# V of four heads at once, by row, in a gated-conv and stick-breaking layer on eight cores

## The edit

V is computed for four heads at once, with tiles of 128 tokens of x stationary and the split weights of four heads streaming 512 columns: eight tiles per group of heads, in parts of three, three and two tiles, placed at heads 0, 3 and 4 in the order of work. One VectorE operation per tile scales by the token's inverse root (turned once to a column per tile, "R") and adds the bias (a tile loaded by DMA). The 32 short tokens (sample and meta) are a product of plain f32 per head, the eight chunks of the contraction in four column groups of TensorE ("vs"), which VectorE adds up. The ring has six slots, K one buffer, gate blocks stand in another order, ScalarE issues the stores of K, and the core's own rows are loaded a second time for the last sum.

```diff
-SLOTS = 8
+SLOTS = 6
+AT_K0, BESIDE_V0 = [("vs", j) for j in range(GROUP)] + [("g_s", 0)], [("z_s", 0)]
+LAST = [[("g_s", 1)],
+        [("g_s", 2), ("g_c", 0), ("g_s", 3), ("co", 0)],
+        [("g_s", 5), ("g_c", 1), ("g_s", 6), ("co", 1)],
+        [("g_c", 2)],
+        [("co", 2)],
+        [("g_c", 3), ("co", 3), ("g_c", 4), ("co", 4)],
+        [("g_c", 5), ("co", 5), ("g_c", 6), ("co", 6)],
+        [("g_c", 7), ("co", 7)]]
+V_TILES = {"a": (1, 2, 3), "b": (4, 5, 6), "c": (7, 8)}
+V_IN_HEAD = {0: ["0c"], 3: ["1a"], 4: ["1b", "1c"]}
+V_SPLITS = {1: [4], 2: [5, 6], 3: [7]}
 def gates_between(h):
-    return [("g_c", 0)] if h == 0 else [("z_s", h)]
+    return [("vs", j) for j in V_SPLITS.get(h, [])] + ([("z_s", h)] if h else [])
...
+        self.stream += self.own[:first_kv] + [("k", 0), ("v", 0)] + self.own[first_kv:] + [("v", j) for j in range(1, GROUP)]
+        self.stream += [("g_s", 0), ("k", 1)] + BESIDE_V0
...
 def used(eng, item):
             if name in "kv":
-                eng.wait_ge(kv_lo, plan.kv.index(item) + 1)
+                eng.wait_ge(w_lo[name], i + 1)
+                if name == "v":
+                    block_full(eng, ("vs", i))
...
 # SyncE
+                    if item == ("g_s", 0):
+                        sp.dma_start(v_bias[:, :], d["b_v"][0]).then_inc(bias_in, 16)
...
 # TensorE
+                def values(part):
+                    g, key = int(part[0]), "V" + part
+                    group_free(pe, key)
+                    pe.wait_ge(w_lo["v"], GROUP * (g + 1))
+                    three = (xh, wvh), (xl, wvh), (xh, wvl)
+                    for n, t in enumerate(V_TILES[part[1]]):
+                        o, (a, e) = group(key)[:, n * BANK:(n + 1) * BANK], key_cols(t)
+                        for k in range(KC):
+                            for m, (left, right) in enumerate(three):
+                                mm = pe.matmul(o, left[:, k, a:e], right[:, k, :, :], start=k == m == 0,
+                                               stop=k == KC - 1 and m == 2)
+                        mm.then_inc(full, 1)
+                def values_of_samples(h):
+                    key = ("vs", h)
+                    bank_free(key)
...
+                    for i in range(KC // GROUP):
+                        for j in range(GROUP):
+                            k = GROUP * i + j
+                            mm = pe.matmul(own_block(key)[j * FIRST:(j + 1) * FIRST, 0:HD], xs[:, k, :],
+                                           raw(("v", h))[:, k * P:(k + 1) * P], start=i == 0, stop=i == 1,
+                                           skip_group_check=True)
...
-                keys_or_values("K0", 0)
-                gates(GATES_AT_K0)
+                keys(0)
+                turn_tiles("R", rx)
+                gates(AT_K0)
                 key_mean(0)
-                keys_or_values("V0", 1)
-                gates(GATES_AT_V0[:2])
-                turn_v(0)
-                gates(GATES_AT_V0[2:])
+                values("0a")
+                gates(BESIDE_V0)
+                values("0b")
                 for h in range(HEADS):
...
                         gates(gates_between(h))
                         key_mean(h + 1)
-                        keys_or_values(f"V{h + 1}", 2 * h + 3)
-                        gates(gates_last(h))
+                        for part in V_IN_HEAD.get(h, []):
+                            values(part)
+                        if h == GROUP - 1:
+                            weigh(h)
+                        gates(LAST[h])
...
 # VectorE
+                def values(part, n):
...
+                    dve.scalar_tensor_tensor(out=v[:, at_slot(t), :, :].rearrange("p j e -> p (j e)"),
+                                             in0=group(key)[:, n * BANK:(n + 1) * BANK],
+                                             scalar=r_col[:, at_slot(t):at_slot(t) + 1], in1=v_bias[:, :], op0=ALU.mult,
+                                             op1=ALU.add).then_inc(...)
+                def values_of_samples(h):
+                    key, small, cols = ("vs", h), v_small[0:FIRST, h, :], slice(h % GROUP * HD, (h % GROUP + 1) * HD)
+                    block_full(dve, key)
...
+                    if h % GROUP == 0:
+                        dve.wait_ge(bias_in, 16 * (h // GROUP + 1))
+                    dve.tensor_copy(small, own_block(key)[0:FIRST, 0:HD]).then_inc(v_small_sum, 1)
+                    for j in range(1, GROUP):
+                        dve.wait_ge(v_small_sum, (GROUP - 1) * h + j)
+                        dve.tensor_tensor(small, own_block(key)[j * FIRST:(j + 1) * FIRST, 0:HD], small, ALU.add
+                                          ).then_inc(v_small_sum if j + 1 < GROUP else block_out(key), 1)
+                    block_read(dve, key)
+                    dve.scalar_tensor_tensor(out=small, in0=small, scalar=r_col[0:FIRST, KT - 1:KT], in1=v_bias[0:FIRST, cols],
+                                             op0=ALU.mult, op1=ALU.add).then_inc(v_small_ok, 1)
...
                 scale_keys(0)
                 square_parts(0)
-                keys(0, GATES_AT_K0)
+                rstd_by_row()
+                gates(AT_K0)
+                keys(0, ([], []))
...
                         copy_a(h)
-                        keys(h + 1, gates_between(h))
+                        beside = [] if h in V_IN_HEAD else LAST[h][:2]
+                        of_samples = [b for b in gates_between(h) if b[0] == "vs"]
+                        gates(of_samples)
+                        keys(h + 1, (gates_between(h)[len(of_samples):], beside))
```

More of the change, by code:

```diff
@@ L111, in __init__ @@
             self.add_own(("C", i), ("h", i), ("B", i), ("z_c", i))
-        for key, pieces in [("own_x", 1), ("q", PIECES), ("x", 1), ("K0", PIECES), ("ss0", 0), ("V0", PIECES), ("VT0", 1)]:
+        for key, pieces in [("own_x", 1), ("q", PIECES), ("x", 1), ("K0", PIECES), ("R", 1), ("ss0", 0),
+                            ("V0a", PIECES), ("V0b", PIECES)]:
             self.use(key, pieces)
         first_kv = self.own.index(("B", KC - 1))
-        self.add_own(*GATES_AT_K0, *GATES_AT_V0)
-        self.stream += self.own[:first_kv] + self.kv[0:2] + self.own[first_kv:]
+        self.stream += self.own[:first_kv] + [("k", 0), ("v", 0)] + self.own[first_kv:] + [("v", j) for j in range(1, GROUP)]
+        self.stream += [("g_s", 0), ("k", 1)] + BESIDE_V0
+        self.add_own(*AT_K0, *BESIDE_V0)
         for h in range(HEADS):
-            before = len(self.own)
             items = []
@@ L128, in __init__ @@
                 self.use(f"ss{h + 1}", 0)
-                self.use(f"V{h + 1}", PIECES)
-                items += self.kv[2 * h + 2:2 * h + 4]
+            for part in V_IN_HEAD.get(h, []):
+                self.use("V" + part, len(V_TILES[part[1]]))
             if h in SAMPLE_HEADS:
                 self.use(f"AS{SAMPLE_HEADS[h]}", 1)
[L133 to L137, removed]
+            items += gates_first(h) + [("v", j) for j in V_SPLITS.get(h, [])]
+            items += [b for b in gates_between(h) if b[0] != "vs"]
+            items += [("k", h + 2)] * (h + 2 < HEADS) + LAST[h]
+            if h == GROUP - 1:
+                self.add_own(*gates_first(h), *gates_between(h), ("pv", h), *LAST[h])
+            else:
+                self.add_own(*gates_first(h), *gates_between(h), *LAST[h], ("pv", h))
             if h in SAMPLE_HEADS:
@@ L192, in build @@
         m1, gs = sb("m_of_conv", [P, KC, OW]), sb("gate_s", [P, KC, OW])
-        small = [sb(f"small{n}", [P, XO]) for n in range(4)]
-        sig, gate, tap, c_sb = small
+        sig, gate = (sb(name, [P, XO]) for name in ("sigmoid_z", "gate_c"))
+        with ExitStack() as of_conv:
+            tap, c_sb = (sb(name, [P, XO], at=of_conv) for name in ("taps", "c"))
+        xs, _ = sb("x_of_samples", [P, KC, FIRST]), sb("unused", [P, 44])
+        with ExitStack() as late:
+            xr_late = sb("own_x_again", [P, KC, OW], at=late)
         xh, xl = sb("x_hi", [P, KC, WIDE], F32R), sb("x_lo", [P, KC, WIDE], F32R)
         w = sb("w_ring", [P, SLOTS, KC * P])
-        wh, wl = sb("w_kv_hi", [P, 2, KC, P], F32R), sb("w_kv_lo", [P, 2, KC, P], F32R)
-        k_small, v_small = sb("k_samples", [P, HEADS, FIRST]), sb("v_samples", [FIRST, HEADS, HD])
+        wkh, wkl = sb("w_k_hi", [P, KC, P], F32R), sb("w_k_lo", [P, KC, P], F32R)
+        with ExitStack() as early:
+            xr = sb("own_x", [P, KC, XO], at=early)
+        wvh, wvl = sb("w_v_hi", [P, KC, GROUP, HD], F32R), sb("w_v_lo", [P, KC, GROUP, HD], F32R)
+        k_small, v_small = sb("k_samples", [P, HEADS, FIRST]), sb("v_samples", [P, HEADS, HD])
+        v_bias, r_col = sb("v_bias", [P, GROUP * HD]), sb("x_rstd_by_row", [P, KT])
         with ExitStack() as norm:
@@ L236, in build @@
         q_sq, q_read, q_ok = sem("q_sq"), sem("q_mean_part_read"), sem("q_ok")
[L237 removed]
+        w_hi, w_lo = {x_: sem(f"w_{x_}_hi_ok") for x_ in "kv"}, {x_: sem(f"w_{x_}_lo_ok") for x_ in "kv"}
```

(176 more changed lines are left out.)

142 lines of the change are left out of this document (78 added, 64 removed).

## The program it belongs to

```python
def in_projection(x, ...):
    xn = rmsnorm(x, norm_g)
    p = jnp.einsum('btd,de->bte', xn, w_in) + b_in
    b_c, c_c, h_c, z_c, q, k, v, z_s, g_c, g_s = jnp.split(p, SPLIT_OFFSETS, axis=-1)
    q, k = per-head rmsnorm of q, k       # 8 heads x 128
...
y_c = silu(z_c) * (B * causal_depthwise_conv3(C * h))
A[t,s] = beta[t,s] * prod_{s<j<t} (1 - beta[t,j]);  beta = sigmoid(q.k / sqrt(128))
y_s = silu(z_s) * sum_s A[t,s] v_s
m = sigmoid(g_c) * (y_c W_co) + sigmoid(g_s) * (y_s W_so);  y = x + m W_o
# also returned: k and v of all rows, the last conv inputs
```

## The kernel as it stood

| | us |
|---|---|
| three runs: median (lowest, highest) | 443.72 (442.63, 447.59) |
| the profiled execution: time / span of its slowest core | 442.95 / 441.1 |
| TensorE busy | 425.3 (96%) |
| VectorE busy | 246.2 (56%) |
| ScalarE busy | 174.1 (39%) |
| one inner head, 205.4 to 240.8: TensorE busy / VectorE / ScalarE | 35.40 / 21.93 / 16.26 of 35.40 |

### Its profile

The page is one execution under the profiler, slowest core; times in us unless marked ns, Lnnn a source line. Parts: engine busy times, 40 slices in busy tenths (PEclk is TensorE's granted clock), DMA queues, the critical chain, the costliest instruction groups (busy, mean ns, idle before and its releaser), DMA issues.

```text
span 441.1 us, 7602 instructions; the slowest of 8 cores (438.1 to 441.1 us)
## 1 busy us (share of the span) xinstructions
PE 425.3 (96%) x3118; PEld 417.6 (95%) x3118; DVE 246.2 (56%) x470; ACT 174.1 (39%) x292; POOL 7.4 (2%) x32
## 2 busy tenths in 40 slices
PE   1998999989999999999999999999999999999997
PEld 1998999989999999999999999999999999998997
DVE  2635642896746666476475485557548456553221
ACT  2143257434543733633543353463345345231000
POOL 4000000000000000000000000000000000000000
PEclk9999999999999999999999999999999999999999
DMA  7999999975106005303501613630731161156981
GB/s 204 327 323 330 316 319 324 293 214 192 48 7 206 39 7 120 126 7 79 168 6 23 224 48 97 184 115 2 188 111 50 54 198 49 37 169 182 313 258 41
DMA packets 21538, 66.12 MB, mean 150 GB/s; under 512 B 2528, under 2 KB 5856, under 8 KB 21504
## 3 DMA queue, kind: packets, MB, share of 16 engines
q1 hardware_dynamic: 21504, 65.64, 48.1%
HBM read 63.71 MB, written 1.92 MB: 149 GB/s over the span
## 4 chain that ended last, share of the span: by engine, by line
PE 91%; DMA 5%; DVE 2%; issue 1%; ACT 1%; SPq 0%; DVEq 0%; ACTq 0%
PE own_bank L434 35%; PE group L496 14%; PE group L498 14%; PE group L497 14%; PE own_bank L551 4%; PE group L517 4%; DMA w_ring<-in_w_z_c 3%; DMA own_x<-in_x_own 1%; PE group L538 1%; PE group L509 1%; PE group L508 1%; PE group L539 1%; PE group L537 1%; PE group L597 0%; PE group L569 0%
## 5 line engine op out<-in xcount | busy, mean ns | idle before, releaser
L434 PE MATMUL own_bank<-own_x_normed,w_ring 128*128 128x144 f32 (+1 forms) x992 | 127.2, 286 | 3.1 <-ACT small L694 1.1
L434 PEld LDWEIGHTS own_bank<-own_x_normed,w_ring 128*128 128x128 f32 x992 | 124.0, 189 | 4.3 <-issue 2.8
L496 PE MATMUL group<-x_hi,w_kv_hi 128*128 128x352 f32 x384 | 124.6, 324 | 0.4 <-issue 0.4
L498 PE MATMUL group<-x_hi,w_kv_lo 128*128 128x352 f32 x384 | 123.4, 321 | 0.0
L497 PE MATMUL group<-x_lo,w_kv_hi 128*128 128x352 f32 x384 | 123.2, 321 | 0.0
L496 PEld LDWEIGHTS group<-x_hi,w_kv_hi 128*128 128x128 f32 x384 | 72.1, 188 | 1.1 <-issue 0.9
L497 PEld LDWEIGHTS group<-x_lo,w_kv_hi 128*128 128x128 f32 x384 | 72.3, 188 | 0.0
L498 PEld LDWEIGHTS group<-x_hi,w_kv_lo 128*128 128x128 f32 x384 | 72.1, 188 | 0.0
L1015 DVE TENSOR_TENSOR k<-group,x_rstd 128x352 f32<-128x352 f32 x24 | 12.5, 523 | 45.6 <-PE group L498 45.6
L762 ACT ACTIVATE k_squared<-k,constants 128x352 f32<-128x352 f32 x24 | 14.2, 590 | 56.9 <-DVE k L1015 56.9
L772 ACT ACTIVATE v_turned<-v_turned,constants 128x352 f32<-128x352 f32 x24 | 13.3, 584 | 56.8 <-DVE v_turned L1015 56.8
(11 more groups left out here) (142 smaller groups left out, 518.3 us busy)
## 6 DMA issues: line engine op xcount, KB each, us to landing
x<-in_x SPq DMA_DIRECT2D x8, 528.0 KB, 12.1
w_ring<-in_w_C SPq DMA_DIRECT2D x8, 512.0 KB, 11.6
w_ring<-in_w_h SPq DMA_DIRECT2D x8, 512.0 KB, 11.7
w_ring<-in_w_B SPq DMA_DIRECT2D x8, 512.0 KB, 11.7
w_ring<-in_w_z_c SPq DMA_DIRECT2D x8, 512.0 KB, 11.8
w_ring<-in_w_q SPq DMA_DIRECT2D x8, 512.0 KB, 10.9
w_ring<-in_w_k SPq DMA_DIRECT2D x8, 512.0 KB, 5.8
w_ring<-in_w_v SPq DMA_DIRECT2D x8, 512.0 KB, 7.8
```

What stands on the lines that cost most here:

```text
L434: mm = pe.matmul(o, raw(key)[:, k * P:(k + 1) * P], r, start=k == 0, stop=k == KC - 1)
L496: pe.matmul(o, wh[:, m % 2, k, :], xh[:, k, cols], start=k == 0, stop=False)
L498: mm = pe.matmul(o, wl[:, m % 2, k, :], xh[:, k, cols], start=False, stop=k == KC - 1)
```

## A guess before measuring

The prediction took TensorE to bound the head stage: 443.7 us, minus 6.5 of work, plus 16 of waits, made 453, lowered to 451.0 us because waits may overlap in part; range 442 to 457.

## On the chip

Change in run time: +4.5%.

| | us |
|---|---|
| changed kernel: median of three runs (lowest, highest) | 464.58 (464.18, 465.57) |
| ratio to the kernel before, 95% interval | 1.0453 (1.0351 to 1.0554) |
| profiled execution: time / span of its slowest core, after (before) | 464.18 / 462.3 (442.95 / 441.1) |
| start to the first K matmul, after (before) | 100.5 (100.4) |
| end of K0 to the start of V, after (before) | 18.5 (2.9) |

The kernel became 21 us slower, and all of it lies between the first K product and the first so block.

The account below looks back on a forecast made before the run.

Parts of the forecast that it names:

- The wait after the first K product: After K0: the first g_s fetch waits for a ring slot, the bias follows it, evictions wait; about 7 us idle TensorE.
- one landing (5.8 us): After K0: a fetch lands after some 5.8 us, and VectorE evicts no short-token product before the bias is there.
- the eviction of one product: After K0: five small VectorE operations of 0.27 us per short-token product, with two banks.
- The waits in the heads: TensorE waits: 3 us in head 2, 1 us each in heads 1, 2, 5 and 6, 1 us in heads 0 and 4.
- the wait behind the two products: Head 2: two short-token products stand before z_s, and their eviction starts only after the copy of A; 3 us.
- The work: TensorE in the head stage: less V and fewer turns, plus short-token products; net about minus 6.5 us.
- the turns of V: Eight turns of V, 0.98 us each, leave and one of the row norm comes: minus 6.9 us.
- the products of the short tokens: Their 128 instructions in four column groups come, at 1.08 us per 32: plus 4.3 us.
- V, where minus 3 to 6 was forecast: V goes from 576 matmuls, 92.7 us, to 384 of 512 columns, 89.9 or about 87 us: minus 3 to 6.
- The discount from 453 to 451: Whole kernel: the sum of 453 us was lowered to 451.0 because waits may overlap in part.

## Looking back

### Why the prediction failed

The direction was right and the size was not: 451 us with a range up to 457 was forecast, and the kernel took 464.6.

**Main cause.** The path of the 32 short tokens, products in four column groups of TensorE with a sum on VectorE, made the kernel slower: with V of these tokens left out (the ring's slots then wait for no such product, either) the changed kernel measured 442.28 us, 0.998 of the kernel before, so the path cost some 21 us. Its products are short on TensorE, 0.57 to 0.62 us each, 4.6 us for all eight; the rest is what waits for them. Of the 21.4 us by which the slowest span shrank, 14.6 lie between the end of the first K product and V (18.5 us against 3.9 without), 5.1 in head 2, and the rest mostly in their plain work in heads 1 and 3.

**The wait after the first K product, forecast at 7 us.** The chain was read rightly: the g_s block's weights wait for a slot of the ring, the bias is fetched behind them, and VectorE needs the bias before it evicts the first product. The longest single wait of TensorE, 7.3 us, is about the forecast one. The sum failed: the stretch took 18.5 us with 6.1 us of work in it at full clock (0.98 for the turn, 2.2 for four products, 1.96 for g_s, 0.97 for the key mean), so 12.4 us were lost on the slowest core. The forecast charged one landing (5.8 us) and the eviction of one product (five operations of 0.27 us); the trace has 6.4 us from the first product to its eviction, and then 4.7 us for three evictions, since four products and g_s pass through two banks; only the 1.6 us of the other three products ran meanwhile. And TensorE's clock, which the forecast put at nothing, went to half in the wait: g_s and the key mean behind it took 5.9 us instead of 2.9, 3 us more. Three runs bear this out. With the bias fetched early the stretch still took 13.7 us; with the evictions shortened, too, 11.5 us on the slowest core, bounded by the fetch of g_s; with the bias late and the wait filled by matmuls that nobody reads, the clock stayed full on five of six cores and the work behind the wait took 3.0 us there.

**The waits in the heads, forecast at 9 us.** The places were right; each but the one in head 4 was larger. Taking as work the durations of the kernel before (scores 1.5, K 11.5, turn 0.98, a gate block 1.96, key mean 0.97, weighing 2.01 us), 0.57 per product of the short tokens and 0.232 us per V matmul, the changed kernel lost 2.2 us in head 0 (forecast 1), 1.7, 1.8 and 1.7 in heads 1, 5 and 6 (1 each), 5.6 in head 2 (4) and 1.0 in head 4 (1): 14 us. In head 2 the wait behind the two products was read rightly, 2.9 us for a forecast of 3; what was not foreseen is the half clock behind it, some 1.7 us. Those in heads 0, 1, 4, 5 and 6 come from V by row itself, as they remain without the short tokens (5.3 us for z_s alone): in the kernel before, V's product or its turn stood at these places. Taking z_s earlier does not mend them: the wait moved to a later gate block, 1.6 to 2.1 us in each of heads 1, 2, 5 and 6.

**The work, forecast at minus 6.5 us.** It came to minus 4.8: minus 6.9 for the turns of V, as forecast, plus 4.6 for the products of the short tokens (forecast 4.3), and minus 2.5 for V, where minus 3 to 6 was forecast. The V parts take 16.65 + 16.69 + 11.40 + 16.66 + 27.83 = 89.2 us, 0.232 us per matmul of 512 columns, against 8 × 11.47 = 91.8 before. A longer stream does not make the column cheaper here. The Trainium skill, "TensorE: Matmul & The Clock Gate", Part 1 ("Wait — 56ns, not 53.3ns?"), states 215.7 ns for back-to-back matmuls of 512 columns at the full clock; by that 384 of them would be an estimated 82.8 us. The trace shows 231.5 ns for this split type at a granted clock of 1.0, and the measurement decides.

**The discount from 453 to 451.** The forecast took 2 us off since "waits may overlap in part". That was wrong: they added. Minus 4.8 of work, 12.4 after the first K product and 14 in the heads make 21.6 us, and the slowest span grew by 21.2. TensorE had waited only 1.4 us after its first K matmul before, so there was little idle time to take them up.

**What balanced.** V by row with no short tokens came out even: about 9.4 us less work (2.5 for the longer matmuls, 6.9 for the turns) against about as much in new waits.

### What to carry to other kernels

When one engine is busy without a gap, a side product of half a microsecond is to be costed by what takes it out of its bank and by what its operands are queued behind, not by its own time: here 4.6 us of matmuls cost 21. The Trainium skill, "TensorEngine Tiling (Array Packing)", "PSUM Bottleneck", says that tiling speeds up TensorE and not the evacuation of PSUM; the trace agrees, with 0.6 us for a product in four column groups and 1.65 us for its eviction. Doing the same tokens as a ninth tile, with 11.1 us of matmuls and one eviction per group of heads, was 12 us faster than doing them so. And the price of a wait on TensorE is not its length alone: here waits of 7.3 and 2.9 us were each followed by work at half clock, about 3 and 1.7 us more.

### What was not expected of the hardware

- TensorE's clock fell to 0.50, 1.2 GHz, and the work right behind the waits was done at that level: the block g_s (4.18 us for 1.96) and the key mean. In head 2 it fell only at 246.7 us, when TensorE had been back at work since 245.36. With the bias fetched early it fell at about 118.3 us, though products of the short tokens had run at 115.6 and 117.3.
- Matmuls of the split type take 0.159 to 0.161 us for 352 columns and 0.232 us for 512, 0.45 ns a column for both: no fixed part per matmul shows between these two sizes.
- Sixteen instructions of plain f32 in four column groups (32 stationary columns, 128 streaming) took 0.57 to 0.62 us, 36 to 39 ns each.
